# A router and two-layer transformer kernel on one core: wide feed-forward matmuls, merged routing, moved tensors

## The chip, the cores and the metric

One core of one Trainium2 chip runs the whole program. The metric is the device time of one execution in microseconds (us), the median of several runs. Five engines run programs of their own and meet at semaphores: PE (TensorE matmul; PEld is its weight load), DVE (VectorE), ACT (ScalarE), POOL (GpSimd) and SP (SyncE, which issues most of the transfers).

## What is computed

256 tokens of width 1024 go through two blocks. The first is a mixer (gated linear attention and dilated attention) and a mixture of 32 experts with two experts per token. The second has two layers, each with a feed-forward, a recurrent mixer with pooling, a cross attention and a second feed-forward. What the change touches is the routing and the four feed-forwards:

```python
g_logits = x @ w_grp + b_grp                       # 4 groups
g_idx = argmax(g_logits); g_prob = softmax(g_logits)[g_idx]
e_logits = (x @ w_exp + b_exp)[group g_idx]        # 8 experts of that group
top_v, top_i = top_k(e_logits, 2)
gate = softmax(top_v) * g_prob                     # expert g_idx * 8 + top_i
...
def swiglu(h, w1, w3, w2):                         # 1024 -> 2816 -> 1024
    return (silu(h @ w1) * (h @ w3)) @ w2
x = x + 0.5 * swiglu(rmsnorm(x, norm), w1, w3, w2)
```

## The kernel before

The program is written engine by engine, and each engine's instructions stand in a fixed order; every wait is a semaphore that another engine marks. Dense weights come from memory in 1 MB loads into a ring of 8 slots. Each load holds two chunks of 128 x 1024. ACT rounds a chunk to its high part (`round_ahead`, L1112), DVE makes the low part as the difference (`rest_ahead`, L1503), and both go to one of 5 chunk buffers. A buffer is free for chunk n+5 when PE has marked `chunk_used` for chunk n. The normalized tokens are split in the same way: `normed` (high and low, features on partitions) holds the input of a stage, the hidden activations lie in `mix_T`.

A product of two split tensors is three matmuls, high x high, high x low and low x high, that add into one PSUM bank. `three` issues them (L528, L529, L530). In the profile a matmul is written out<-moving,stationary. In `features`, which makes 128 output features by 256 tokens from one chunk, the chunk is the stationary side, and the 256 token columns move: 8 steps k of three matmuls.

`ffn(r)` runs 22 loops f; each has two such chunks (w1 and w3), whose sums lie side by side in one bank, and then the down product of the loop before, 12 matmuls of 512 columns in which the chunk moves. There are four feed-forwards, and so 88 loops. At f = 0 the sums of squares of the tokens are not yet a row; PE spreads them (`spread`, L585, inside f = 1), and DVE copies the row (`take_row`, L1527). For each f DVE does L1943 (bank times the row of inverse rms), waits for ACT's silu (L1344), L1946 (the product of the two halves), waits for ACT's rounding (L1348), and L1948 (the low part of the hidden activations, in `mix_T_lo`), after which PE may do `down(f)`:

```python
e.wait_ge(*W("chunk_used", up_chunk(n0, f, 1)))
e.tensor_tensor(tiles(up), tiles(loose[f % 4][:, :]), on_pair(row), ALU.mult)...   # L1943
e.wait_ge(*W("silu", r, f))
e.tensor_tensor(h, s, up[:, T:2 * T], ALU.mult)...                                # L1946
e.wait_ge(*W("hidden_hi", r, f))
e.tensor_tensor(hidden_split.lo[:, f % 2, :], h, hidden_split.hi[...], ALU.subtract)...  # L1948
```

The router stage comes between the mixer and the experts. PE makes the 36 logits of each of two token tiles with 24 matmuls each, into a bank each, and marks `logits` per tile. ACT writes the normalized tokens (`work`, L1275) and their high part, turned by an access pattern that steps by 8 elements (L1278); POOL makes their low part (`work_rest`, L2130). DVE's `route_tokens` goes through one tile and then through the other: most of its instructions are `settled`, which means that DVE waits on a semaphore that the instruction itself marks. The last one of the second tile (L1801) marks `routed`; PE then counts the tokens of each expert (L767), DVE's `plan_blocks` makes the places (L1813 to L1821), PE continues (L774), and then the tokens are gathered for the experts (L809). Expert weights, 192 loads of 1 MB, use the 8 ring slots and the room of the 5 chunk buffers. 13 of them are issued before the routing is known; each further one waits until the expert in its slot has been used. The experts multiply 512-column products from those slots (L832, L869).

Of the kernel before, what the change touches and what calls it, by code (L numbers as in the profile page):

```python
# [7 lines left out]
F32 = mybir.dt.float32  # L8
# [7 lines left out]
P = 128  # L16
T = 256
# [147 lines left out]
class Split:  # L165

    def __init__(self, hi, lo):
        self.hi = hi
        self.lo = lo

# [153 lines left out]
def build(nc, a, out):  # L324
    with ExitStack() as ctx:
# [6 lines left out]

        const_at = a["constants_at"]
# [13 lines left out]
        normed = split("normed_T", P, DT, T)  # L347
# [12 lines left out]
        small_split = split("w_small", P, DT, N_LOGITS + LOWRANK)  # L360
# [15 lines left out]
        banks = [ctx.enter_context(nc.psum_tensor(f"bank_{i}", [P, 512], F32)) for i in range(8)]  # L376
        y_banks, loose = banks[0:4], banks[4:8]
# [148 lines left out]
        def tensor_program(e):  # L526
# [5 lines left out]
            def features(n, out_ap, src, key=None):  # L532
# [368 lines left out]
            def extra_blocks():  # L901
                e.wait_ge(*W("planned"))
                more = e.value_load(extra_expert[0:1, EXTRA:EXTRA + 1], min_val=0, max_val=EXTRA)
                with e.If(more > 0):
                    for b in range(EXTRA):
                        e.wait_ge(*W("extra_gpsimd", "extra_hot", b))
                        if b:
                            e.wait_ge(*W("extra_vector", "extra_result", b - 1))
# [37 lines left out]
            def ffn(r):  # L946
# [152 lines left out]
        def scalar_program(e):  # L1099
# [80 lines left out]
            def mixer():  # L1180
# [4 lines left out]
                e.activation(small_split.hi[:, :, :], w_small[:, :, :], ACT.Copy).then_inc(*M("small_hi"))  # L1185
# [85 lines left out]
            def router():  # L1271
                norm("router", normed, vector("norm2_g"))
                e.wait_ge(*W("inverse_rms", "router"))
                for t in range(TT):
# [999 lines left out]
```

## Time and profile before

| | |
|---|---|
| median of 3 runs | 1982.99 us (1981.71 to 1983.73) |
| profiled execution | 1981.57 us, span 1979.8 us |
| mean granted TensorE clock | 0.965 |
| PE busy | 1805.2 us (91%), 10982 matmuls |
| DVE busy | 979.5 us (49%) |
| ACT busy | 766.5 us (39%) |
| POOL busy | 43.6 us (2%) |
| transfers | 428.32 MB, mean 216 GB/s |

Matmuls are pipelined in the trace, so one has a duration of 0.28 us though the next starts 0.12 us later. The pace of PE is read from start to start. A row of the timeline is start, duration, engine, line, operation, out<-in, and in brackets how long the engine was idle before it and what it waited for.

### The profile page before, as it was taken

The page shows a single profiled execution, that of the slowest core. Times are in us where ns is not written, and L with a number is a line of the kernel's source. Part 1 is how long each engine was busy: PE and PEld are TensorE (multiplying, and loading weights), DVE is VectorE, ACT ScalarE, POOL GpSimd, SP SyncE. Part 2 cuts the span into 40 slices and gives each one's busy share as a digit, 9 for nine tenths or more (in the row PEclk, how much of TensorE's full clock was granted, in tenths as well). Part 3 has the DMA queues.
Part 4 walks back from the last instruction along what each step waited for, and adds up shares of the span by engine and source line. Part 5 has one row for each costly group of instructions (what it writes and reads, how often), then busy time and mean ns, then how long its engine had stood idle before and what let it go on. Part 6 is the DMA issues. An engine that isn't in the chain of part 4 may idle for free.

```text
span 1979.8 us, 26369 instructions
## 1 busy us (share of the span) xinstructions
PE 1805.2 (91%) x10982; PEld 1431.6 (72%) x10982; DVE 979.5 (49%) x1398; ACT 766.5 (39%) x1122; POOL 43.6 (2%) x34
## 2 busy tenths in 40 slices
PE   7978699989898869999889999999999898989997
PEld 6846344334333369999778789998998778879996
DVE  5654311101111066566965466666656785446564
ACT  6444101001010054446345454445444644545443
POOL 0001000000000000000200000000000020000000
PEclk9977699999999989999999999999999899999999
DMA  9414199999999965554345345555555424525540
GB/s 336 138 43 149 79 421 421 421 422 421 421 421 421 410 227 192 191 186 161 107 139 180 107 150 180 184 190 170 192 191 171 151 89 155 183 88 171 183 159 32
DMA packets 194986, 428.32 MB, mean 216 GB/s; under 512 B 9888, under 2 KB 136112, under 8 KB 170288
## 3 DMA queue, kind: packets, MB, share of 16 engines
q1 hardware_dynamic: 192976, 422.92, 58.2%
q10 hardware_dynamic: 1888, 3.67, 0.5%
q8 instruction: 90, 1.47, 0.3%
q14 instruction: 32, 0.26, 0.0%
HBM read 425.51 MB, written 1.05 MB: 215 GB/s over the span
## 4 chain that ended last, share of the span: by engine, by line
PE 72%; DMA 14%; DVE 8%; ACT 3%; issue 2%; SPq 1%; DVEq 0%; ACTq 0%
PE bank L528 19%; PE bank L529 18%; PE bank L530 18%; DMA arena<-in_expert_w 13%; PE bank L832 6%; PE bank L869 2%; DVE chunk_lo L1503 2%; PE bank L602 1%; PE bank L573 1%; PE bank L809 1%; ACT chunk_hi L1112 1%; PE bank L811 1%; PE bank L1061 1%; PE bank L628 1%; PE bank L881 1%
## 5 line engine op out<-in xcount | busy, mean ns | idle before, releaser
L1503 DVE TENSOR_TENSOR chunk_lo<-arena,chunk_hi 128x1024 fp32r<-128x1024 f32 x416 | 510.6, 1253 | 267.7 <-ACT chunk_hi L1112 267.7
L528 PE MATMUL bank<-normed_T_hi,chunk_hi 128*128 128x256 f32 x1824 | 516.4, 283 | 12.7 <-DVE normed_T_lo L1534 7.3
L1112 ACT ACTIVATE chunk_hi<-arena 128x1024 fp32r<-128x1024 f32 x416 | 425.3, 1050 | 245.3 <-PE bank L530 243.3
L529 PE MATMUL bank<-normed_T_lo,chunk_hi 128*128 128x256 f32 x1824 | 512.9, 281 | 0.0
L530 PE MATMUL bank<-normed_T_hi,chunk_lo 128*128 128x256 f32 x1824 | 512.7, 281 | 0.0
L528 PEld LDWEIGHTS bank<-normed_T_hi,chunk_hi 128*128 128x128 f32 x1824 | 344.0, 189 | 19.0 <-issue 8.9
L529 PEld LDWEIGHTS bank<-normed_T_lo,chunk_hi 128*128 128x128 f32 x1824 | 344.4, 189 | 3.7
L530 PEld LDWEIGHTS bank<-normed_T_hi,chunk_lo 128*128 128x128 f32 x1824 | 344.3, 189 | 0.0
L528 PE MATMUL bank<-chunk_hi,mix_T_hi 128*128 128x512 f32 x512 | 205.5, 401 | 2.0 <-issue 1.1
L529 PE MATMUL bank<-chunk_lo,mix_T_hi 128*128 128x512 f32 x512 | 203.6, 398 | 0.0
L530 PE MATMUL bank<-chunk_hi,mix_T_lo 128*128 128x512 f32 x512 | 203.0, 397 | 0.0
L832 PE MATMUL bank<-arena,v_tok 128*64 128x512 f32 x512 | 116.3, 594 | 20.9 <-DMA arena<-in_expert_w 20.9
L832 PE MATMUL bank<-arena,q_T 128*64 128x512 f32 x512 | 116.4, 594 | 12.4 <-DMA arena<-in_expert_w 11.0
L1882 DVE TENSOR_TENSOR scratch<-scratch,bank 128x512 f32<-128x512 f32 x16 | 11.0, 688 | 228.0 <-issue 213.8
L869 PE MATMUL bank<-arena,scratch 128*64 128x512 f32 x512 | 113.4, 595 | 10.8 <-issue 10.8
L1344 ACT ACTIVATE scratch<-scratch 128x256 f32<-128x256 f32 x88 | 36.8, 419 | 222.3 <-DVE scratch L1943 222.3
L528 PEld LDWEIGHTS bank<-chunk_hi,mix_T_hi 128*128 128x128 f32 x512 | 97.3, 190 | 24.4 <-issue 2.2
L530 PEld LDWEIGHTS bank<-chunk_hi,mix_T_lo 128*128 128x128 f32 x512 | 96.8, 189 | 23.8
L529 PEld LDWEIGHTS bank<-chunk_lo,mix_T_hi 128*128 128x128 f32 x512 | 96.9, 189 | 19.0
L832 PEld LDWEIGHTS bank<-arena,v_tok 128*64 128x64 f32 x512 | 40.5, 137 | 93.9 <-issue 93.9
L832 PEld LDWEIGHTS bank<-arena,q_T 128*64 128x64 f32 x512 | 40.5, 137 | 84.8 <-issue 68.2
L869 PEld LDWEIGHTS bank<-arena,scratch 128*64 128x64 f32 x512 | 40.9, 137 | 72.8 <-issue 72.8
(312 smaller groups left out, 1930.1 us busy)
## 6 DMA issues: line engine op xcount, KB each, us to landing
arena<-in_expert_w SPq DMA_DIRECT2D x192, 1024.0 KB, 24.1
arena<-in_ffn_w SPq DMA_DIRECT2D x132, 1024.0 KB, 5.2
arena<-in_w_in SPq DMA_DIRECT2D x32, 1024.0 KB, 7.5
arena<-in_xa_wkv SPq DMA_DIRECT2D x16, 1024.0 KB, 5.4
arena<-in_w_out SPq DMA_DIRECT2D x12, 1024.0 KB, 5.2
arena<-in_xa_wq SPq DMA_DIRECT2D x8, 1024.0 KB, 5.1
arena<-in_xa_wo SPq DMA_DIRECT2D x8, 1024.0 KB, 4.9
k_T<-in_mem ACTq DMA_DIRECT2D x2, 1024.0 KB, 4.8
```

The lines of the kernel that those rows point to most:

```text
L528: e.matmul(out_ap, lhs.hi, rhs.hi, start=first, stop=False)
L529: e.matmul(out_ap, lhs.hi, rhs.lo, start=False, stop=False)
L530: return e.matmul(out_ap, lhs.lo, rhs.hi, start=False, stop=last)
L573: last = e.transpose(loose[k // 2][:, k % 2 * T + t * P:k % 2 * T + (t + 1) * P], src[:, t, k * P:(k + 1) * P], ident)
L602: last = e.matmul(bank[:, h * P:(h + 1) * P], xk[part:part + L.dk, tile * T + jt * P:tile * T + (jt + 1) * P], xq[part:part + L.dk, tile * ...
L628: last = e.matmul(bank[:, h * P:(h + 1) * P], attn[:, block, h * P:(h + 1) * P], v_tok[:, jt, h * LIN_DV:(h + 1) * LIN_DV], start=(i == 0) ...
L809: e.matmul(bank[:, :], work_split.hi[:, t, k * P:(k + 1) * P], hot_of[q % 2][:, t, :], start=(t == 0), stop=False)
L832: last = e.matmul(bank[i * SLOTS:(i + 1) * SLOTS, :], x_T[k][:, at + i * SLOTS:at + (i + 1) * SLOTS], expert_tile(pair, i, matrix, k), sta ...
L869: last = e.matmul(down_bank(pair, column)[i * SLOTS:(i + 1) * SLOTS, :], hidden_T[:, at:at + SLOTS], expert_tile(pair, i, 2, j)[:, column ...
L1112: e.activation(chunk_part(c, chunks[c % CHUNKS].hi), chunk_source(c), ACT.Copy).then_inc(*M("chunk_hi", c))
L1344: e.activation(s, scaled_up[f % 2][:, 0:T], ACT.Silu).then_inc(*M("silu", r, f))
L1503: e.tensor_tensor(lo, chunk_source(c), hi.bitcast(F32), ALU.subtract).then_inc(*M("chunk_lo", c))
```

## The change

The feed-forwards use a new `wide_features`. The high and the low part of `normed` now lie in one tensor, and for each k one matmul moves both, 512 columns, against the chunk's high part; a second one of 256 columns adds the chunk's low part times the tokens' high part. The two halves of the 512 columns are added up later, by a new DVE instruction, a reduction over pairs of elements 256 columns apart. A chunk's result fills a whole bank, so that loop f uses two of the four banks and PE waits for the reduction of loop f-2. The other dense products keep `features`.

The router's weights lie side by side as high and low part, so that 48 matmuls become 32; both token tiles share a bank and one signal. `route_tokens` handles both tiles in one pass of instructions that span the tiles, and marks `chosen` before the gates are computed; PE waits for that. ACT makes the tokens' high part straight from `resid`, and `work` later. The low part moves from POOL to DVE, ahead of the wait for the logits. `plan_blocks` counts with two instructions in place of five. `constants` (rows of 2049 elements), `vectors` and `logit_bias` are allocated last, which shifts the addresses of the tensors behind them.

```diff
+        def beside(name):
+            x = ctx.enter_context(nc.sbuf_tensor(name, [P, 2, DT, T], F32R))
+            return Split(x[:, 0, :, :], x[:, 1, :, :], x[:, :, :, :].rearrange("p s k t -> p k s t"))
...
-        constants = sb("constants", P, a["constants"].shape[1])
-        vectors = sb("vectors", P, n_vec + DT)
-        logit_bias = sb("logit_bias", P, N_LOGITS)
...
-        normed = split("normed_T", P, DT, T)
+        normed = beside("normed_T")
...
+        constants = sb("constants", P, a["constants"].shape[1])
+        vectors = sb("vectors", P, n_vec + DT)
+        logit_bias = sb("logit_bias", P, N_LOGITS)
...
+            def wide_features(n, bank, src, key=None):
+                chunk = chunks[n % CHUNKS]
+                w = Split(*(x.rearrange("p (t n) -> p t n", t=DT) for x in (chunk.hi, chunk.lo)))
+                halves = tiles(bank)
+                def high(k):
+                    return e.matmul(halves, w.hi[:, k, :], src.both[:, k, :, :], start=(k == 0), stop=(k == DT - 1),
+                                    skip_group_check=True)
+                def low(k):
+                    return e.matmul(halves[:, 0, :], w.lo[:, k, :], src.hi[:, k, :], start=False, stop=False,
+                                    skip_group_check=True)
+                e.wait_ge(*W("chunk_lo", n))
+                for k in range(DT):
+                    if key and k % 2 == 0:
+                        e.wait_ge(*W("normed_lo", key, k // 2))
+                    last = [step(k) for step in ((high, low) if k == 0 else (low, high))][-1]
+                last.then_inc(*M("chunk_used", n))
...
                 for f in range(n_f):
-                    bank = loose[f % 4]
-                    if f > 3:
-                        e.wait_ge(*W("up_scaled", r, f - 4))
+                    if f > 1:
+                        e.wait_ge(*W("up_added", r, f - 2))
                     for j in range(2):
-                        features(up_chunk(n0, f, j), bank[:, j * T:(j + 1) * T], normed, r if f == j == 0 else None)
+                        wide_features(up_chunk(n0, f, j), loose[f % 2 * 2 + j], normed, r if f == j == 0 else None)
...
                     e.wait_ge(*W("chunk_used", up_chunk(n0, f, 1)))
-                    e.tensor_tensor(tiles(up), tiles(loose[f % 4][:, :]), on_pair(row), ALU.mult).then_inc(
-                        *M("up_scaled", r, f))
+                    parts = loose_banks[:, f % 2 * 1024:(f % 2 + 1) * 1024].rearrange("p (j s t) -> p j t s", s=2, t=T)
+                    e.tensor_reduce(tiles(up), parts, AX.X, ALU.add).then_inc(*M("up_added", r, f))
+                    e.wait_ge(*W("up_added", r, f))
+                    e.tensor_tensor(tiles(up), tiles(up), on_pair(row), ALU.mult).then_inc(*M("up_scaled", r, f))
...
                 for t in range(TT):
+                    hi_and_lo = loose[0][:, 2 * t * N_LOGITS:2 * (t + 1) * N_LOGITS]
                     for k in range(DT):
-                        last = three(loose[t][:, 0:N_LOGITS], normed[:, k, t * P:(t + 1) * P], w_router[:, k, :],
-                                     k == 0, k == DT - 1)
-                    last.then_inc(*M("routing_tensor", "logits", t))
+                        x = normed[:, k, t * P:(t + 1) * P]
+                        e.matmul(hi_and_lo.rearrange("p (h n) -> p h n", h=2), x.hi, small_both[:, k, :, 0:N_LOGITS],
+                                 start=(k == 0), stop=False, skip_group_check=True)
+                        last = e.matmul(hi_and_lo[:, 0:N_LOGITS], x.lo, w_router.hi[:, k, :], start=False,
+                                        stop=(k == DT - 1), skip_group_check=True)
+                last.then_inc(*M("routing_tensor", "logits"))
                 rank = loose[2]
-                e.wait_ge(*W("routing_vector", "routed"))
+                e.wait_ge(*W("routing_vector", "chosen"))
...
                 for t in range(TT):
+                    e.activation(by_rows(work_split.hi[:, t, :]), by_columns(resid[:, t, :]), ACT.Copy,
+                                 scale=rms_of("router")[:, t:t + 1]).then_inc(*M("work_hi", t))
...
+                e.activation(one[:, :, 12:13], one[:, :, 11:12], ACT.Exp).then_inc(*M("routing_scalar", "second_exp"))
+                for t in range(TT):
                     e.activation(work[:, t, :], resid[:, t, :], ACT.Copy, scale=rms_of("router")[:, t:t + 1]).then_inc(
                         *M("work", t))
-                    e.wait_ge(*W("work", t))
-                    e.activation(by_rows(work_split.hi[:, t, :]), by_columns(work[:, t, :]), ACT.Copy).then_inc(
-                        *M("work_hi", t))
...
+                for t in range(TT):
+                    e.wait_ge(*W("work_hi", t))
+                    e.scalar_tensor_tensor(by_rows(work_split.lo[:, t, :]), by_columns(resid[:, t, :]),
+                                           rms_of("router")[:, t:t + 1], by_rows(work_split.hi[:, t, :].bitcast(F32)),
+                                           ALU.mult, ALU.subtract).then_inc(*M("work_lo", t))
+                e.wait_ge(*W("routing_tensor", "logits"))
+                settled(e.tensor_reduce(logits, loose[0][:, 0:4 * N_LOGITS].rearrange("p (t h n) -> p t n h", t=TT, h=2),
+                                        AX.X, ALU.add))
...
+                for t in range(TT):
+                    last = e.tensor_tensor(by_group(chosen[:, :, :], t), to_groups(group8, t), in_group(t), ALU.mult)
+                last.then_inc(*M("routing_vector", "chosen"))
+                e.wait_ge(*W("routing_scalar", "second_exp"))
...
-                settled(e.tensor_scalar(more, count, float(SLOTS), None, ALU.is_gt))
-                for k in range(2, T // SLOTS):
-                    settled(e.tensor_scalar(tmp, count, float(k * SLOTS), None, ALU.is_gt))
-                    last = e.tensor_tensor(more, more, tmp, ALU.add)
-                    if k < T // SLOTS - 1:
-                        settled(last)
-                last.then_inc(*M("routing_vector", "more_blocks"))
+                over = by_expert[:, 4:4 + T // SLOTS - 1]
+                settled(e.tensor_scalar(over, index[0:N_EXPERTS, 1:T // SLOTS], float(SLOTS), count, ALU.mult, ALU.is_lt))
+                e.tensor_reduce(more, over, AX.X, ALU.add).then_inc(*M("routing_vector", "more_blocks"))
...
-            def work_rest():
-                for t in range(TT):
-                    e.wait_ge(*W("work_hi", t))
-                    e.tensor_tensor(by_rows(work_split.lo[:, t, :]), by_columns(work[:, t, :]),
-                                    by_rows(work_split.hi[:, t, :].bitcast(F32)), ALU.subtract).then_inc(
-                                        *M("work_lo", t))
```

On DVE at the start of a feed-forward the instructions stand as follows before the change (`attn` holds the row of inverse rms, `scratch` the up products, `mix_T_lo` the hidden low part):

```order
L1522 TENSOR_SCALAR gate_tok<-constants,stats 128x128 x2
L1503 TENSOR_TENSOR chunk_lo<-arena,chunk_hi 128x1024 x2
L1527 COPY attn<-bank 128x256
L1943 TENSOR_TENSOR scratch<-bank,attn 128x512
L1946 TENSOR_TENSOR scratch<-scratch 128x256
L1948 TENSOR_TENSOR mix_T_lo<-scratch,mix_T_hi 128x256
```

After the change the same place on DVE reads:

```order
L1556 TENSOR_SCALAR gate_tok<-constants,stats 128x128 x2
L1537 TENSOR_TENSOR chunk_lo<-arena,chunk_hi 128x1024 x2
L1561 COPY attn<-bank 128x256
L1998 TENSOR_REDUCE scratch<-loose_banks 128x512
L2000 TENSOR_TENSOR scratch<-scratch,attn 128x512
L2002 TENSOR_TENSOR scratch<-scratch 128x256
L2004 TENSOR_TENSOR mix_T_lo<-scratch,mix_T_hi 128x256
```

The reduction stands between the copy of the row and the multiplication by it, and the multiplication now reads what the reduction wrote.

On DVE at the start of the router stage the order before is this (the routing of one tile begins at L1771; the tokens' low part isn't on this engine):

```order
L1517 RECIPROCAL stats<-stats 128x2
L1771 SCALAR_TENSOR_TENSOR scratch<-bank,stats,logit_bias 128x36
L1773 MEMSET scratch 128x8
L1774 COPY scratch<-scratch 128x4
L1775 MAX scratch<-scratch 128x8
L1776 MAX_INDEX picks<-scratch 128x8
```

With the change it is this:

```order
L1551 RECIPROCAL stats<-stats 128x2
L1812 MEMSET scratch 128x2x8
L1815 SCALAR_TENSOR_TENSOR mix_T_lo<-resid,stats,mix_T_hi 128x1024 x2
L1819 TENSOR_REDUCE scratch<-loose_banks 128x2x36
L1821 TENSOR_TENSOR scratch<-scratch,stats 128x2x36
L1823 TENSOR_TENSOR scratch<-scratch,logit_bias 128x2x32
L1824 TENSOR_TENSOR scratch<-scratch,logit_bias 128x2x4
L1825 MAX scratch<-scratch 128x8
```

The two long instructions of L1815 now stand ahead of the routing on its engine, and each routing instruction spans both tiles (2x36, 2x32).

## Rows read from the trace of the kernel before

**Rows 1.** The page: the chain of work that ended last, shares by engine.

```profile
PE 72%; DMA 14%; DVE 8%; ACT 3%; issue 2%; SPq 1%; DVEq 0%; ACTq 0%
```

**Rows 2.** Windows: length, busy PE, PEld, DVE, ACT, POOL, then PEclk, DMA share, GB/s.

```profile
715.00:890.00 175.00, 174.73 (x1247) 163.81 (x1246) 107.55 (x133) 80.28 (x108) 0.00 (x0) 1.00 0.54 178
220.00:233.00 13.00, 10.63 (x32) 7.76 (x32) 4.44 (x8) 2.90 (x5) 0.00 (x0) 0.67 0.00 1
```

**Rows 3.** Timeline of PE in one loop of the first feed-forward.

```profile
800.02 0.28 PE L529 MATMUL bank<-normed_T_lo,chunk_hi 128*128 128x256 f32 x1
...
803.45 0.39 PE L528 MATMUL bank<-chunk_hi,mix_T_hi 128*128 128x512 f32 x1
...
806.24 0.28 PE L528 MATMUL bank<-normed_T_hi,chunk_hi 128*128 128x256 f32 x1
```

**Rows 4.** Timeline of DVE in two loops of the same feed-forward.

```profile
732.79 3.50 DVE L1503 TENSOR_TENSOR chunk_lo<-arena,chunk_hi 128x1024 fp32r<-128x1024 f32 x3 [0.53 <-ACT chunk_hi L1112]
...
803.65 0.69 DVE L1943 TENSOR_TENSOR scratch<-bank,attn 128x512 f32<-128x512 f32 x1 [0.46 <-PE bank L530]
...
806.68 2.36 DVE L1503 TENSOR_TENSOR chunk_lo<-arena,chunk_hi 128x1024 fp32r<-128x1024 f32 x2 [0.52 <-ACT chunk_hi L1112]
```

**Rows 5.** Groups by line on DVE: count | busy us, mean ns | idle before.

```profile
L1503 DVE TENSOR_TENSOR chunk_lo<-arena,chunk_hi 128x1024 fp32r<-128x1024 f32 x416 | 510.6, 1253 | 267.7 <-ACT chunk_hi L1112 267.7
L1943 DVE TENSOR_TENSOR scratch<-bank,attn 128x512 f32<-128x512 f32 x88 | 60.8, 691 | 38.7 <-PE bank L530 38.6
...
L2058 DVE TENSOR_REDUCE stats<-bank 128x2 f32<-128x512 f32 x8 | 5.5, 685 | 6.3 <-PE bank L1050 6.3
```

**Rows 6.** Timeline at the start of the first feed-forward, DVE and PE.

```profile
723.99 0.42 DVE L1527 COPY attn<-bank 128x256 f32<-128x256 f32 x1 [3.24 <-PE bank L585]
...
726.53 0.43 DVE L1948 TENSOR_TENSOR mix_T_lo<-scratch,mix_T_hi 128x256 fp32r<-128x256 f32 x1 [0.48 <-ACT mix_T_hi L1348]
...
727.06 0.47 PE L528 MATMUL bank<-chunk_hi,mix_T_hi 128*128 128x512 f32 x1 [0.27 <-issue]
```

**Rows 7.** Timeline at the end of the first feed-forward, DVE and PE.

```profile
899.02 0.42 DVE L1948 TENSOR_TENSOR mix_T_lo<-scratch,mix_T_hi 128x256 fp32r<-128x256 f32 x1 [0.48 <-ACT mix_T_hi L1348]
...
899.53 0.47 PE L528 MATMUL bank<-chunk_hi,mix_T_hi 128*128 128x512 f32 x1
```

**Rows 8.** Timeline of the router stage: PE's weight loads, ACT and POOL.

```profile
185.26 0.29 PEld L528 LDWEIGHTS bank<-w_small_hi,normed_T_hi 128*128 128x128 f32 x1 [3.83 <-DVE normed_T_lo L1534]
...
189.70 0.33 PEld L528 LDWEIGHTS bank<-w_small_hi,normed_T_hi 128*128 128x128 f32 x1
...
186.67 1.15 ACT L1275 ACTIVATE k_T<-resid,stats 128x1024 f32<-128x1024 f32 x1
187.85 2.12 ACT L1278 ACTIVATE mix_T_hi<-k_T 128x1024 fp32r<-128x1024 f32 x1
...
193.25 2.85 POOL L2130 TENSOR_TENSOR mix_T_lo<-k_T,mix_T_hi 128x1024 fp32r<-128x1024 f32 x1 [0.34 <-ACT mix_T_hi L1278]
```

**Rows 9.** Timeline of the router stage: DVE's second pass and PE behind it.

```profile
201.61 0.26 DVE L1771 SCALAR_TENSOR_TENSOR scratch<-bank,stats,logit_bias 128x36 f32<-128x36 f32 x1
...
205.76 0.16 DVE L1791 RECIPROCAL scratch<-scratch 128x1 f32<-128x1 f32 x1
205.96 0.16 DVE L1792 TENSOR_TENSOR scratch<-scratch 128x1 f32<-128x1 f32 x1
...
208.17 0.19 DVE L1801 TENSOR_TENSOR gates<-scratch 128x32 f32<-128x32 f32 x1
208.41 0.64 PE L767 MATMUL bank<-chosen,constants 128*128 128x32 f32 x2 [12.72 <-DVE gates L1801]
210.32 0.23 DVE L1813 SCALAR_TENSOR_TENSOR scratch<-bank,chosen 128x64 f32<-128x64 f32 x1 [1.96 <-PE bank L770]
...
218.21 0.17 DVE L1842 TENSOR_TENSOR slot_of<-bank,scratch 128x7 f32<-128x7 f32 x1
218.29 0.15 DVE L1843 COPY gate_of_block<-bank 128x7 f32<-128x7 f32 x1
```

More of the change, by code:

```diff
@@ L165, with __init__ @@
 class Split:
-    def __init__(self, hi, lo):
+    def __init__(self, hi, lo, both=None):
         self.hi = hi
         self.lo = lo
+        self.both = both
     def __getitem__(self, at):
@@ L906, in extra_blocks @@
                         e.wait_ge(*W("extra_gpsimd", "extra_hot", b))
+                        e.wait_ge(*W("work", 1))
                         if b:
@@ L1804, in route_tokens, with column @@
-                last.then_inc(*M("routing_vector", "routed"))
-                e.wait_ge(*W("routing_vector", "routed"))
+                r, pk = by_tile(route), by_tile(picks[:, :])
+                logits, group8, top8, hot = r[:, :, 0:36], r[:, :, 36:44], r[:, :, 44:52], r[:, :, 52:56]
+                own, top2, pick1, pick2, one = (r[:, :, 56:88], r[:, :, 88:96], r[:, :, 96:104], r[:, :, 104:112],
+                                                r[:, :, 112:128])
+                def column(i, n):
+                    return one[:, :, i:i + 1].broadcast_to([P, TT, n])
@@ new lines, in route_tokens @@
+                settled(e.tensor_reduce(logits, loose[0][:, 0:4 * N_LOGITS].rearrange("p (t h n) -> p t n h", t=TT, h=2),
+                                        AX.X, ALU.add))
+                settled(e.tensor_tensor(logits, logits, rms_of("router").unsqueeze(2).broadcast_to([P, TT, N_LOGITS]),
+                                        ALU.mult))
+                e.tensor_tensor(own, logits[:, :, N_GROUPS:], bias(N_GROUPS, N_EXPERTS), ALU.add)
+                settled(e.tensor_tensor(group8[:, :, 0:N_GROUPS], logits[:, :, 0:N_GROUPS], bias(0, N_GROUPS), ALU.add))
@@ new lines, in route_tokens @@
+                for t in range(TT):
+                    last = e.tensor_tensor(by_group(logits[:, :, 0:N_EXPERTS], t), by_group(own, t), in_group(t), ALU.mult)
+                settled(last)
+                e.wait_ge(*W("routing_scalar", "group_exp"))
+                e.reciprocal(one[:, :, 10:11], one[:, :, 9:10])
+                settled(e.tensor_reduce(group8, logits[:, :, 0:N_EXPERTS].rearrange("p t (g e) -> p t e g", g=N_GROUPS),
+                                        AX.X, ALU.add))
+                e.max(top2[:, 0, :], group8[:, 0, :])
@@ new lines, in route_tokens @@
+                settled(e.max(top2[:, 1, :], group8[:, 1, :]))
+                e.tensor_tensor(one[:, :, 11:12], top2[:, :, 1:2], top2[:, :, 0:1], ALU.subtract).then_inc(
+                    *M("routing_vector", "top_difference"))
+                e.max_index(pk[:, 0, :], top2[:, 0, :], group8[:, 0, :])
+                settled(e.max_index(pk[:, 1, :], top2[:, 1, :], group8[:, 1, :]))
+                settled(e.tensor_copy(one[:, :, 0:8], pk))
+                e.tensor_tensor(pick1, among(PER_GROUP), column(0, PER_GROUP), ALU.is_equal)
@@ new lines, in route_tokens @@
+                settled(e.tensor_tensor(pick2, among(PER_GROUP), column(1, PER_GROUP), ALU.is_equal))
+                settled(e.tensor_tensor(group8, pick1, pick2, ALU.add))
+                for t in range(TT):
+                    last = e.tensor_tensor(by_group(chosen[:, :, :], t), to_groups(group8, t), in_group(t), ALU.mult)
+                last.then_inc(*M("routing_vector", "chosen"))
+                e.wait_ge(*W("routing_scalar", "second_exp"))
+                settled(e.tensor_scalar(one[:, :, 13:14], one[:, :, 12:13], 1.0, None, ALU.add))
@@ new lines, in route_tokens @@
+                settled(e.reciprocal(one[:, :, 14:15], one[:, :, 13:14]))
+                settled(e.tensor_tensor(one[:, :, 13:14], one[:, :, 14:15], one[:, :, 10:11], ALU.mult))
+                settled(e.tensor_tensor(one[:, :, 15:16], one[:, :, 13:14], one[:, :, 12:13], ALU.mult))
+                e.tensor_tensor(top8, pick1, column(13, PER_GROUP), ALU.mult)
+                settled(e.tensor_tensor(top2, pick2, column(15, PER_GROUP), ALU.mult))
+                settled(e.tensor_tensor(top8, top8, top2, ALU.add))
@@ L1807, in plan_blocks @@
+                for t in range(TT):
+                    last = e.tensor_tensor(by_group(gates[:, :, :], t), to_groups(top8, t), in_group(t), ALU.mult)
+                settled(last)
             def plan_blocks():
@@ L1810, in plan_blocks @@
                 by_expert = plan[0:N_EXPERTS, 64:128]
-                count, more, tmp, begin = (by_expert[:, i:i + 1] for i in range(4))
+                count, more, begin = (by_expert[:, i:i + 1] for i in range(3))
                 e.wait_ge(*W("routing_tensor", "counted"))
```

94 lines of the change are left out of this document (33 added, 61 removed).

## The prediction

> **What bounds the kernel now.** Start with the chain of waits [rows 1]: PE holds 72% of it, transfers 14%, DVE 8%. The shares mix stages, so the next view is the table of windows [rows 2]. In the first feed-forward PE is busy for 174.73 of 175 us at a granted clock of 1.00, DVE for 107.55, ACT for 80.28, and the transfers use 0.54 of their time: there PE's own instructions set the time, and an instruction less on PE is time saved as long as DVE keeps up. From 220 to 233 us, at the end of the routing, the transfers stand at 0.00 and 1 GB/s: the 13 expert loads that need no routing are in, and the next one waits until an expert has been used. So in the router stage every microsecond of its chain, DVE and PE in turn, delays the whole expert stage. The timelines then give the prices.
>
> **Up products.** In the loop before, a 256-column matmul follows the last one after 0.1183 us (29 steps from 800.02 to 803.45), a 512-column one after 0.2325 us (12 steps from 803.45 to 806.24) [rows 3]. Per k, three of 256 take 0.3549; one of 512 and one of 256 take 0.3508. The saving is 4.1 ns per k, times 8 k, times 2 chunks, times 88 loops: **-5.8 us**. The 512-column matmuls of these rows change their weights each time as well, so they are the nearest row. Bounds: 512 columns at 2.4 GHz, the level of a clock of 1.00, last 0.2133, so the saving is at most 23 ns per k or 33 us; if one of 512 costs two of 256, it is nothing.
>
> **The reduction.** The trace has no DVE instruction that reads 1024 elements of PSUM in steps. A reduction of 512 contiguous ones takes 685 ns, and 512 elements more cost 1253 - 691 = 562 ns [rows 5]: 1.25 us, and 0.05 for the wait on itself, as 205.76 to 205.96 minus 0.16 shows for a short one [rows 9]: 1.30 us per loop. If a step costs twice per element it is 0.69 + 3 x 0.56 = 2.37; no row of DVE here is quicker per element. I take 1.30, since the rate of 1.1 ns per element is common to L1503 and L1943, from SBUF and PSUM.
>
> Where does it lie? In the middle of a feed-forward, beside PE: DVE's chain from L1943 to its next chunk takes 806.68 - 803.65 = 3.03 us, three chunks back to back take 3.50 [rows 4], so a loop needs 6.53 before and 7.83 now, against PE's 8.48 (48 x 0.1183 + 12 x 0.2325 = 8.47), which becomes 8.40. It is covered, with 0.6 us to spare, and PE's new wait for the reduction of loop f-2 is over a loop earlier. At the start it is not: PE's down(0) starts at 727.06, with 0.27 idle before it, 0.10 after DVE's L1948 ends at 726.96, and that chain begins with the copy of the row, for which DVE had been idle for 3.24 us [rows 6]. In the new order the reduction stands behind this copy. At the end it is not either: down(21) has L1948's end at 899.44 just before it, 899.53 [rows 7], and no other matmuls are left. Two exposed places in four feed-forwards: 8 x 1.30 = **+10.4 us**. The first feed-forward's rows stand for all four.
>
> **Router.** Logits: 21 weight loads from 185.26 to 189.70 make 0.211 each [rows 8]; 32 instead of 48 end near 192.4. But DVE first makes two low parts. ACT's high parts, now from `resid`, start at 186.67 and take 2.12 each, to 190.95; the second low part comes after that. Its price on DVE lies between 1.25 (contiguous, [rows 5]) and POOL's 2.85 for the same pattern [rows 8]; 2.05, the middle, gives 193.0. From there to `chosen` I count 15 settled steps at 0.20 and some 13 that needn't settle at 0.08 (218.21 to 218.29) [rows 9]: 4.0, and 0.4 for the wider first ones, so 197.4. The second pass before, 6.75 from 201.61 to 208.36, bounds it from above, 4.0 from below. PE's count, which started at 208.41 after 12.72 idle [rows 9], starts 11.0 earlier. DVE computes the gates during PE's count (some 1.9 us beside 1.96); 0.2 may stick out. `plan_blocks` loses three settled steps: -0.4, as the reduction left costs a little more. POOL's two instructions, and ACT's `work`, which moves behind the exponentials, have nobody waiting in this stretch. Sum **-11.2 us**, bounds -7.5 (2.85 for a low part and 6.75 for the pass) and -12.2. It reaches the end undiminished, since expert loads wait for the routing [rows 2].
>
> **Memory.** The matmuls whose moving tokens lie 32 bytes off a multiple of 64 keep the pace per column of those that move an aligned chunk (0.462 and 0.454 ns) [rows 3]. Moving tensors: **0**; bounds 0 and what is inside the first term's.
>
> **Sum:** -5.8 + 10.4 - 11.2 = -6.6 on the profiled execution's 1981.57 us gives 1975.0; the median stands 1.4 above that execution, so **1976.4 us**. A measurement tells 0.2% or 4.0 us from no change.
>
> **Rivals.**
> - *The reduction becomes the bound* (slower). Reading pairs 256 columns apart costs twice per element: 2.37 + 0.05 in DVE's loop makes 2.42 + 6.53 = 8.95 us, over PE's 8.40; each loop then is 0.47 longer than before, 88 x 0.47 = 41; the exposed places add up to 8 x 2.42 = 19; minus 11.2: near 2032. It turns slower than before by over 4.0 at about 1.9 us for the reduction, where the loop just passes PE's (1.95 + 6.53 = 8.48 is 0.08 over 8.40: 88 x 0.08 = 7.0, exposed 8 x 1.95 = 15.6, less 5.8 and 11.2). For it: ACT's copy with a step of 8 elements takes 2.12 against 1.15 without [rows 8]. Against: that step is in SBUF, and the rate of DVE is 1.1 ns per element from either memory. The Trainium skill, page "Advanced Engine Details and Errata", section "PSUM Cachelines", gives lines of 8 bytes and wants every two consecutive elements contiguous, which it says of matmuls first; the reduction breaks that for each element. By that rule this rival holds, the ACT row agrees, and no row of PSUM here shows it. Chance 0.14.
> - *The weight load sets the pace* (faster). 0.1183 is 11.7 ns above 256 columns at 2.4 GHz (0.1067); if this belongs to the change of weights, 8 of 24 changes per chunk fall away: 8 x 176 x 11.7 ns = 16.5 instead of 5.8, and 1965.7. Against: at 512 columns the surplus is 19 ns, so it grows with columns [rows 3]. Chance 0.16.
> - *The router's gain comes only in part*: the tokens' low parts keep DVE past the logits, or the gather and the loads behind the routing have waits of their own. With half of the gain 1982.0, with none 1987.6. Chance 0.14, of which 0.04 beyond 0.2% slower.
> - *The exposed places are covered* (PE has work there, or the chain is shorter elsewhere): 10.4 falls away, 1966. The rows at both places speak against it. Chance 0.04.
>
> **Chances.** The forecast has 0.52; inside it the reduction at up to 1.6 us (+2.4), the router at -7.5 (+3.7) and an up saving of nothing (+5.8) carry 0.14 to within 4.0 of before. Faster: 0.38 + 0.16 + 0.04 = 0.58. Slower: 0.14 + 0.04 = 0.18. The same: 0.14 + 0.10 = 0.24. The range holds the forecast with its bounds, the fast rival and the router's: from 1965 to 1988; outside lie the reduction as the bound and the larger part of the up products' far bound, under 0.2 together.
>
> **What would show it.** Up loops of about 8.40 us from down to down; the reduction near 1.25 us; in the first feed-forward PE idle for over 1 us before down(0) and before down(21); the logits near 192.4; PE's count near 197.5; the first expert product some 11 us earlier than 233. A reduction over 1.9 us, or DVE without idle time in the loops, would make the forecast wrong on the slow side; a 512-column up matmul under 0.225 us on the fast one.

## The result, and the profile after

The changed kernel takes 1967.38 us in the median of 4 runs (1962.83 to 1968.40), 1982.73 before (4 runs). The ratio is 0.991, 95% interval 0.9898 to 0.9923: faster by 15 to 20 us. The forecast was 1976.4 us: the right way, but 6.6 us where the medians moved by 15.4. The profiled execution has a span of 1964.9 us, 14.9 less than that of before.

The page of the changed kernel, line of part 1:

```profile
PE 1785.9 (91%) x9558; PEld 1360.1 (69%) x9558; DVE 1080.1 (55%) x1467; ACT 764.8 (39%) x1121; POOL 38.1 (2%) x32
```

DVE has 100 us more to do, PE 1424 matmuls less. In the chain that ended last, PE's share goes from the 72% of [rows 1] to 70%, DVE's from 8 to 9 and ACT's from 3 to 4. The window of the first feed-forward, as in [rows 2] (columns as there):

```profile
703.50:878.50 175.00, 173.46 (x917) 148.64 (x916) 131.67 (x151) 79.13 (x107) 0.00 (x0) 0.99 0.54 178
```

PE is still full in the feed-forward, with 1.3 us more idle time than before, and the transfers still rest at the end of the routing (a share of 0.00 from 207.2 to 220.2 us).

**One loop.** The timeline of PE in the first feed-forward, as [rows 3]:

```profile
783.76 0.39 PE L536 MATMUL bank<-chunk_hi,mix_T_hi 128*128 128x512 f32 x1
...
786.48 0.39 PE L557 MATMUL loose_banks<-normed_T,chunk_hi 128*128 128x512 f32 x1
...
792.07 0.39 PE L536 MATMUL bank<-chunk_hi,mix_T_hi 128*128 128x512 f32 x1
```

A loop takes 792.07 - 783.76 = 8.31 us. The 32 up matmuls take 5.59 (forecast 16 x 0.3508 = 5.61). The 12 down matmuls, which the change doesn't touch, take 2.72, or 0.2267 each; before it was 2.79 [rows 3]. That is what the forecast had not seen.

**The reduction** is as long as forecast (1.25):

```profile
L1998 DVE TENSOR_REDUCE scratch<-loose_banks 128x512 f32<-128x1024 f32 x88 | 107.6, 1223 | 27.6 <-PE loose_banks L557 27.3
```

**Both ends of a feed-forward**, timeline of DVE and PE, against [rows 6, 7]:

```profile
712.83 0.42 DVE L1561 COPY attn<-bank 128x256 f32<-128x256 f32 x1 [3.66 <-PE bank L614]
713.28 1.22 DVE L1998 TENSOR_REDUCE scratch<-loose_banks 128x512 f32<-128x1024 f32 x1
...
716.62 0.42 DVE L2004 TENSOR_TENSOR mix_T_lo<-scratch,mix_T_hi 128x256 fp32r<-128x256 f32 x1 [0.48 <-ACT mix_T_hi L1382]
...
717.15 0.47 PE L536 MATMUL bank<-chunk_hi,mix_T_hi 128*128 128x512 f32 x1 [1.54 <-issue]
...
887.53 0.50 PE L536 MATMUL bank<-chunk_hi,mix_T_hi 128*128 128x512 f32 x1 [1.13 <-DVE mix_T_lo L2004]
```

At the start PE's idle time before down(0) rises from 0.27 to 1.54, at the end from nothing to 1.13 us before down(21). The row at the start says "issue", but the instruction that ends just before, 0.11 us earlier, is DVE's low part.

**The router stage.** Two rows of the kernel before, beside [rows 8, 9]: the ACT instruction that opens the stage, and the first expert product.

```profile
186.43 0.20 ACT L1125 ACTIVATE stats<-stats 128x2 f32<-128x2 f32 x1
...
233.02 1.51 PE L832 MATMUL bank<-arena,q_T 128*64 128x512 f32 x6
```

The changed kernel, timeline of ACT, DVE and PE:

```profile
185.66 0.20 ACT L1158 ACTIVATE stats<-stats 128x2 f32<-128x2 f32 x1
...
188.17 4.21 DVE L1815 SCALAR_TENSOR_TENSOR mix_T_lo<-resid,stats,mix_T_hi 128x1024 fp32r<-128x1024 f32 x2 [2.17 <-ACT mix_T_hi L1308]
192.30 0.29 DVE L1819 TENSOR_REDUCE scratch<-loose_banks 128x72 f32<-128x144 f32 x1
...
196.53 0.29 DVE L1851 TENSOR_TENSOR chosen<-scratch 128x32 f32<-128x32 f32 x2
...
196.88 0.64 PE L800 MATMUL loose_banks<-chosen,constants 128*128 128x32 f32 x2 [5.35 <-DVE chosen L1851]
...
220.20 2.37 PE L865 MATMUL loose_banks<-arena,q_T 128*64 128x512 f32 x10
```

The last logits end at 191.53, 0.8 us before DVE is through with the low parts (2.1 us each); the pass takes 4.52 us from 192.30 to 196.82; PE's count starts 11.5 us earlier, the first expert product 12.8. Not all of this is the change. ACT's `stats` comes 0.8 us earlier as well, so that PE's count follows it after 11.2 us where it was 22.0. The gather takes 9.8 us for 10.65, since PE's clock is granted at half for its first 4.0 us where it was 6.1; but in e2, e5, e6 and e15 below, which route as the kernel before does, the gather takes 9.35 to 9.8 us too. What is left of the change is 10.77 us up to PE's count and 0.46 from there to the gather, 11.2 us.

**Where the time went.** Start times in two traces of the same program differ by some us outside the feed-forwards, since the stretches in which PE's clock is granted at half differ (139 us of them in the profile before, 124 after). From the copy of the row to the last addition of a feed-forward (L1527 to L1920, L1561 to L1974) they hardly do: all four of them, and two traces of one kernel (e4, e12), agree within 0.06 us. This stretch is the yardstick below. The copies stand at 723.99 [rows 6] and 712.83; the last additions of the first feed-forward, before and after, end 179.9 and 179.05 us later:

```profile
901.80 2.08 DVE L1920 SCALAR_TENSOR_TENSOR resid<-bank,resid 128x512 f32<-128x512 f32 x3
...
889.84 2.04 DVE L1974 SCALAR_TENSOR_TENSOR resid<-bank,resid 128x512 f32<-128x512 f32 x3
```

| against before | first expert product | each feed-forward |
|---|---|---|
| changed kernel | -12.8 | -0.82 |
| e1, tensors moved alone | -4.1 | +0.39 |
| e2, wide products alone | +1.0 | +1.58 |
| e3, router alone | -11.7 | +0.02 |
| e4, narrow ends | -13.3 | -3.16 |
| e13, early reduction at the start | -13.1 | -2.09 |
| e14, narrow ends, other addresses | -13.5 | -3.43 |

The middle column carries a few us of this noise: without any change to the router e1 shows -4.1, e6 -1.2 and e2 +1.0.

Forecast per feed-forward: (10.4 - 5.8) / 4 = +1.15. Four times the difference, 7.9 us, is nearly the whole of the miss. Some 6 us of it are the down matmuls: twelve of them take 2.73 us for 2.80 (mean of 80 loops at full clock), in 88 loops. The rest is mostly the up products, where a step of the changed kernel takes 0.3493 us, against 0.3552 before and a forecast of 0.3508.

### The profile page after: what moved, and what is told of

Its sections match the earlier page's. It is cut to its first block, busy times and chain, and to the rows that moved or that the text cites. A ratio compares the mean times of both kernels' runs of the same rounds, so it can differ in the third digit from the quotient of the medians.

```text
span 1964.9 us, 23594 instructions
## 1 busy us (share of the span) xinstructions
PE 1785.9 (91%) x9558; PEld 1360.1 (69%) x9558; DVE 1080.1 (55%) x1467; ACT 764.8 (39%) x1121; POOL 38.1 (2%) x32
## 3 DMA queue, kind: packets, MB, share of 16 engines
q8 instruction: 79, 1.29, 0.3%
HBM read 425.51 MB, written 1.05 MB: 217 GB/s over the span
## 4 chain that ended last, share of the span: by engine, by line
PE 70%; DMA 14%; DVE 9%; ACT 4%; issue 3%; DVEq 0%; ACTq 0%; SPq 0%
PE loose_banks L557 17%; DMA arena<-in_expert_w 13%; PE loose_banks L561 8%; PE bank L536 8%; PE bank L537 7%; PE bank L538 7%; PE loose_banks L865 6%; DVE chunk_lo L1537 2%; PE loose_banks L536 2%; PE loose_banks L538 2%; PE loose_banks L537 2%; PE loose_banks L902 2%; PE loose_banks L602 1%; ACT chunk_hi L1145 1%; PE loose_banks L842 1%
## 5 line engine op out<-in xcount | busy, mean ns | idle before, releaser
L557 PE MATMUL loose_banks<-normed_T,chunk_hi 128*128 128x512 f32 x1408 | 496.8, 397 | 4.5 <-DVE normed_T L1568 4.5
L561 PE MATMUL loose_banks<-normed_T,chunk_lo 128*128 128x256 f32 x1408 | 365.5, 280 | 0.0
L557 PEld LDWEIGHTS loose_banks<-normed_T,chunk_hi 128*128 128x128 f32 x1408 | 259.0, 188 | 55.9 <-issue 5.5
L561 PEld LDWEIGHTS loose_banks<-normed_T,chunk_lo 128*128 128x128 f32 x1408 | 266.4, 189 | 15.6
L865 PE MATMUL loose_banks<-arena,v_tok 128*64 128x512 f32 x512 | 116.4, 595 | 21.1 <-DMA arena<-in_expert_w 21.1
L865 PE MATMUL loose_banks<-arena,q_T 128*64 128x512 f32 x512 | 116.4, 595 | 12.5 <-DMA arena<-in_expert_w 11.2
L902 PE MATMUL loose_banks<-arena,scratch 128*64 128x512 f32 x512 | 113.4, 595 | 10.8 <-issue 10.8
L1998 DVE TENSOR_REDUCE scratch<-loose_banks 128x512 f32<-128x1024 f32 x88 | 107.6, 1223 | 27.6 <-PE loose_banks L557 27.3
L536 PE MATMUL loose_banks<-normed_T,chunk_hi 128*128 128x256 f32 x320 | 91.4, 286 | 2.6 <-DVE normed_T L1568 2.6
L902 PEld LDWEIGHTS loose_banks<-arena,scratch 128*64 128x64 f32 x512 | 41.0, 137 | 72.6 <-issue 72.6
```

The source lines that it names most:

```text
L536: e.matmul(out_ap, lhs.hi, rhs.hi, start=first, stop=False)
L557: return e.matmul(halves, w.hi[:, k, :], src.both[:, k, :, :], start=(k == 0), stop=(k == DT - 1), skip_group_check=True)
L561: return e.matmul(halves[:, 0, :], w.lo[:, k, :], src.hi[:, k, :], start=False, stop=False, skip_group_check=True)
L865: last = e.matmul(bank[i * SLOTS:(i + 1) * SLOTS, :], x_T[k][:, at + i * SLOTS:at + (i + 1) * SLOTS], expert_tile(pair, i, matrix, k), sta ...
L902: last = e.matmul(down_bank(pair, column)[i * SLOTS:(i + 1) * SLOTS, :], hidden_T[:, at:at + SLOTS], expert_tile(pair, i, 2, j)[:, column ...
L1998: e.tensor_reduce(tiles(up), parts, AX.X, ALU.add).then_inc(*M("up_added", r, f))
```

## The experiments

Theory A after the result: the down matmuls are quicker because the moved tensors lie at other addresses. Theory B: they are quicker because the up products between them changed. Addresses are counted from the order and the sizes of the allocations: in the kernel before the chunks begin at 128 within 256 bytes, `normed` and `mix_T` at 96; in the changed kernel all at 128. The pace of a kind of matmul is the mean step between starts in the trace, stretches at half clock left out.

### One part at a time

**e1, the tensors moved alone.**

```diff
-        constants = sb("constants", P, a["constants"].shape[1])
-        vectors = sb("vectors", P, n_vec + DT)
-        logit_bias = sb("logit_bias", P, N_LOGITS)
         resid = sb("resid", P, TT, D)
...
         picks = ctx.enter_context(nc.sbuf_tensor("picks", [P, 16], U32))
+        constants = sb("constants", P, a["constants"].shape[1])
+        vectors = sb("vectors", P, n_vec + DT)
+        logit_bias = sb("logit_bias", P, N_LOGITS)
```

> The kernel before with the three odd-rowed tensors allocated last and nothing else. Theory A (addresses set PE's pace): the 512-column matmuls whose stationary side is mix_T or normed go from 0.233 to 0.227 us, and the 256-column ones that move tokens go from 0.118 to 0.120; over 1056 + 528 of the first and 4224 + 1632 of the second the two cancel, -9.8 and +9.4 us, so the time is within 2 us of before. Theory B (the paces changed because the up products did): both paces stay at 0.233 and 0.118, time within 1 us of before. The trace tells A from B, the time does not.

Paces: 0.2286 us for 512 columns with `mix_T` stationary and 0.1198 for 256 (before 0.2332 and 0.1184). Timeline of PE, twelve down matmuls in 2.74 us, where [rows 3] have 2.79:

```profile
800.01 0.40 PE L528 MATMUL bank<-chunk_hi,mix_T_hi 128*128 128x512 f32 x1
...
802.75 0.28 PE L528 MATMUL bank<-normed_T_hi,chunk_hi 128*128 128x256 f32 x1
```

Theory A holds and B falls. Ratio 0.9983, 0.9975 to 0.9992, some 3 us, a little more than expected; the feed-forwards lose 0.39 us each, and what it gains lies ahead of the experts, where e6 and e15 with the same paces gain 1.2 and 1.7; how much of it is the edit stays open.

**e2, the wide products alone.**

```diff
-                        features(up_chunk(n0, f, j), bank[:, j * T:(j + 1) * T], normed, ...)
+                        wide_features(up_chunk(n0, f, j), loose[f % 2 * 2 + j], normed, ...)
...
+                    e.tensor_reduce(tiles(up), parts, AX.X, ALU.add)
```

> The kernel before with the wide up products and the reduction alone. Theory A: down matmuls stay at 0.233, the loops gain what the up products gain, and the exposed reductions cost 8 x 1.22 = 9.8 us; if the up pair takes 0.350 as in the changed kernel that is 9.8 - 7.1 = +2.7 us. Theory B: down matmuls at 0.227 here too, so +2.7 - 6.5 = -3.8 us.

Ratio 1.0023, 1.0013 to 1.0033: slower by 3 to 7 us. The down matmuls stay at 0.2332. The wide pair takes 0.3522 us against 0.3552 for three narrow ones (mean of 80 whole loops at full clock): 3.0 ns a step saved, 1.1 us per feed-forward, and the ends cost 2.7. By itself this part of the change is a loss.

**e3, the router alone.**

```diff
-                e.wait_ge(*W("routing_vector", "routed"))
+                e.wait_ge(*W("routing_vector", "chosen"))
```

with the whole of the router's edits, and neither wide products nor moved tensors.

> The kernel before with the router's part alone. The trace of the changed kernel has PE's count 11.5 us earlier and the first expert product 12.8 earlier, of which 0.9 is an earlier rise of the granted clock in the gather. If all of it reaches the end: -11 to -13 us. If the expert loads take it back: between 0 and -5.

Ratio 0.9934, 0.9922 to 0.9947, or 11 to 15 us. In the trace the first expert product is 11.7 us earlier, and the experts' last product 11.5: it gets through the stage of loads. From ACT's `stats` to PE's count it takes 11.2 us here too.

**e4, narrow ends.** Loops 0 and 21 of each feed-forward use the three-matmul product and no reduction.

```diff
+                    narrow = (0, n_f - 1)
...
+                        if f in narrow:
+                            features(up_chunk(n0, f, j), loose[f % 2 * 2][:, j * T:(j + 1) * T], normed, ...)
```

> The changed kernel with the three-matmul products and no reduction in the first and the last loop of each feed-forward. If the reductions at both ends are exposed as forecast: 8 x 1.22 = 9.8 us less than the changed kernel, less some 0.08 x 8 = 0.6 for the narrower products: near 1958 us. If they are covered there: 1967 to 1968.

1957.0 us, ratio 0.9858, 0.9843 to 0.9873: below the interval of the changed kernel. Each feed-forward is 2.34 us shorter than in it, 9.4 us together. PE's idle time before down(0) is 0.29 us, back to what it was [rows 6].

**e13, only the start.** In loop 0 the reduction goes ahead of the copy of the row.

```diff
                     if f == 0:
...
+                        first = loose_banks[:, 0:1024].rearrange("p (j s t) -> p j t s", s=2, t=T)
+                        e.tensor_reduce(tiles(scaled_up[0][:, 0:2 * T]), first, AX.X, ALU.add).then_inc(
+                            *M("up_added", r, 0))
                         take_row(r)
```

> The changed kernel with the first loop's reduction moved ahead of the copy of the row, where DVE had been idle; the last loop as in the changed kernel. If the exposed cost lies half at each end: PE's gap before the first down product falls from 1.93 to about 0.7 us, four times 1.2, and the time is some 5 us below the changed kernel and some 5 above the one with both ends narrow: a ratio of 0.988 or 0.989. If the start isn't on the path: 0.991 as the changed kernel.

Timeline of DVE and PE at the start:

```profile
709.26 1.22 DVE L1995 TENSOR_REDUCE scratch<-loose_banks 128x512 f32<-128x1024 f32 x1 [0.40 <-PE loose_banks L557]
...
715.59 0.48 PE L536 MATMUL bank<-chunk_hi,mix_T_hi 128*128 128x512 f32 x1 [0.29 <-issue]
```

The reduction now runs in what was idle time, ahead of the copy at 712.52, and PE waits 0.29 us. Each feed-forward gains 1.27 us over the changed kernel, 5.1 in all, as expected. The ratio, 0.9869 (0.9853 to 0.9885), is lower than the 0.988 or 0.989 I had expected; the further 4 us lie outside the feed-forwards in its trace and aren't explained by the edit. Beside e12 below, both ends narrow at 0.9867, the times don't tell one exposed end from none; the feed-forward stretches do.

### What about the addresses

A tensor of unused bytes allocated ahead of another moves that one and all behind it.

**e5, 32 bytes between `normed` and `mix_T`, in the kernel before.**

```diff
+        pad = sb("pad", P, 8)
         mix_T = split("mix_T", P, DT, T)
```

> The kernel before with 32 unused bytes between normed and mix_T: mix_T and what lies behind it now begin at a multiple of 64 bytes, normed stays 32 off. If the address of the stationary tensor sets the pace of the 512-column matmuls: those on mix_T go to 0.227, those on normed stay at 0.233. If the address of the moving tokens sets that of the 256-column ones: those that move normed stay at 0.118, those that move mix_T go to 0.120. Time: 1056 x -6 ns and 384 x +1.6 ns, about -5.7 us. If the alignment isn't the cause, but where the constants lie: all paces as before, no change.

Ratio 0.9975, 0.9964 to 0.9986, about 5 us, as expected. Matmuls that move `normed` stay at 0.1183 and those that move `mix_T` go to 0.1200; `normed` stationary stays at 0.2332. The down matmuls only go part of the way, 0.2285 to 0.2307, and a feed-forward gains 0.7 us, 2.8 in all, where the expectation had some 6: that the time fits is in part luck.

**e6, 32 bytes ahead of `normed`, in the kernel before.**

```diff
+        pad = sb("pad", P, 8)
         normed = split("normed_T", P, DT, T)
```

> The kernel before with 32 unused bytes ahead of normed, so that normed and mix_T begin at multiples of 64 and the constants stay where they were. Alignment as the cause: 0.227 for all 512-column products with weights on the moving side, 0.120 for all 256-column ones, as in the run that moved the three tensors. The constants' place as the cause: 0.233 and 0.118.

0.2286 and 0.1198, as in e1, with the constants where they had been: it is the address, not the constants' place. e6, e8 and e15 were run once each, for their paces; their times (1982.42, 1972.27 and 1981.70 us) carry no argument.

**e8, `normed` 32 bytes on and `mix_T` 64, in the changed kernel.**

```diff
+        pad = sb("pad", P, 8)
         normed = beside("normed_T")
+        pad_2 = sb("pad_2", P, 8)
         mix_T = split("mix_T", P, DT, T)
```

> The changed kernel with normed 32 bytes off a multiple of 64 and mix_T at one. By the alignment theory down matmuls stay at 0.227, the 256-column products that move normed return to 0.118, the 512-column ones with normed stationary to 0.233, and the wide pair goes from 0.350 to the 0.352 of the run with the wide products alone. By the theory of the constants' place everything stays as in the changed kernel.

A miss. Down stands at 0.2338 us though `mix_T` is at a multiple of 64; products that move `normed` take 0.1167, and the wide pair 0.3485 where 0.352 was expected. The twelve down matmuls, from the first to the next up matmul:

```profile
800.50 0.40 PE L538 MATMUL bank<-chunk_hi,mix_T_hi 128*128 128x512 f32 x1
...
803.31 0.39 PE L559 MATMUL loose_banks<-normed_T,chunk_hi 128*128 128x512 f32 x1
```

2.81 us, against 2.72 in the changed kernel.

**e10, narrow ends and a smaller step.**

```diff
+        pad = sb("pad", P, 4)
         normed = beside("normed_T")
```

> The kernel with narrow first and last loops, and 16 unused bytes ahead of normed, so that normed and mix_T lie 16 bytes off a multiple of 64. If every offset from 64 bytes costs the stationary side alike, the 512-column matmuls return to 0.233 and the time is some 9 us longer (1584 x 6 ns), less 3 us if the 256-column ones return to 0.118; if a smaller unit than 64 counts, nothing changes and the time stays near 1957 us.

The allocation rounds the 16 bytes up to 32, so this is both tensors 32 on, and says nothing on smaller units. Down 0.2333, products that move `normed` 0.1169, ratio 0.9892 (0.9876 to 0.9909), some 6 us above e4.

**e11, narrow ends, `normed` 32 bytes on, `mix_T` 128**, and **e12, e4 once more** beside it.

```diff
+        pad = sb("pad", P, 8)
         normed = beside("normed_T")
+        pad_2 = sb("pad_2", P, 24)
         mix_T = split("mix_T", P, DT, T)
```

> The kernel with narrow first and last loops, with normed 32 bytes off a multiple of 128 and mix_T at a multiple of 128. If offsets within 128 bytes set the paces, and not those within 64: down matmuls 0.227 (mix_T at 0), 256-column products that move normed 0.117, wide pairs 0.3485 to 0.3495, 512-column products with normed stationary 0.233. Time against the same kernel with both at 0: 1632 x -2.9 ns, 1280 x -0.9 ns and 528 x +6 ns, about -2.7 us. If a multiple of 64 were enough, down would have stood at 0.227 where mix_T lay 64 off, and it stood at 0.234.

> The kernel with narrow first and last loops once more, unchanged, beside the variant with normed 32 bytes off: ratio to before again near 0.986.

Another miss: down at 0.2325, though `mix_T` is at a multiple of 128; ratio 0.9899 (0.9883 to 0.9916). e12 repeats e4: 0.9867 (0.9849 to 0.9885), down at 0.2274. In all kernels at 0.227 the chunks and `mix_T` begin at the same place within 256 bytes, at 128. Two runs ask whether that is the cause.

**e14, narrow ends, `mix_T` 256 bytes on and `normed` 32.**

```diff
+        pad = sb("pad", P, 8)
         normed = beside("normed_T")
+        pad_2 = sb("pad_2", P, 56)
         mix_T = split("mix_T", P, DT, T)
```

> The kernel with narrow first and last loops, mix_T 256 bytes further on (at 128 within 256 bytes, as the chunks) and normed 32 bytes further on. If the offset within 256 bytes decides: down matmuls at 0.227, 256-column products that move normed at 0.117, wide pairs near 0.349, 512-column ones with normed stationary at 0.233; the time 1 to 3 us below the same kernel with both at 128. If the place as such decides: down at 0.232 to 0.234, and the time 3 to 6 us above.

Down 0.2273, products that move `normed` 0.1167, the wide pair 0.2316 + 0.1180 = 0.3496. Each feed-forward gains another 0.27 us over e4. 1956.66 us, ratio 0.9866 (0.985 to 0.9883), not to be told from e4.

**e15, the kernel before with chunks, `normed` and `mix_T` all at 96 within 256 bytes.**

```diff
+        pad = sb("pad", P, 56)
         arena = sb("arena", P, SLOTS_OF_LOADS * UNIT)
+        pad_2 = sb("pad_2", P, 8)
         normed = split("normed_T", P, DT, T)
```

> The kernel before with its arena moved by 224 bytes and normed by another 32, so that the chunks, normed and mix_T all begin at 96 within 256 bytes. If it is the relation of the moving and the stationary address that sets the pace: 0.227 for 512 and 0.120 for 256 columns, as with all at 128. If it is the address itself: 0.233 and 0.118, as before.

Timeline of PE, the down matmuls of a loop and then the up matmuls up to the next down:

```profile
803.57 0.40 PE L530 MATMUL bank<-chunk_hi,mix_T_hi 128*128 128x512 f32 x1
...
806.32 0.28 PE L530 MATMUL bank<-normed_T_hi,chunk_hi 128*128 128x256 f32 x1
...
812.07 0.40 PE L530 MATMUL bank<-chunk_hi,mix_T_hi 128*128 128x512 f32 x1
```

Twelve down matmuls in 2.75 us, 48 up matmuls in 5.75 or 0.1198 each: the paces of e6, at an address that alone, in the kernel before, had given 2.79 and 0.1183 [rows 3]. So the token tensors' address alone doesn't set the pace; how it lies to the chunk's does. A run with the chunks moved alone is missing. So it isn't excluded that the chunk's own address has an effect too, which here just makes up for the token tensors', in both kinds of matmul at once.

| token tensor minus chunk, within 256 bytes | `mix_T` stationary, chunk moves, 512 columns | chunk stationary, `normed` moves, 256 columns |
|---|---|---|
| 0 | 0.227 to 0.229 (changed kernel, e1, e4, e6, e12, e13, e14, e15); 0.2285 to 0.2307 (e5) | 0.120 (changed kernel, e1, e4, e6, e12, e15) |
| 32 | 0.233 (e10) | 0.117 (e8, e10, e11, e14) |
| 64 | 0.234 (e8) | not tried |
| 128 | 0.232 (e11) | not tried |
| -32 | 0.233 (before, e2, e3) | 0.118 (before, e2, e3, e5) |

Products outside the feed-forwards agree. With `normed` stationary and the chunk's low part moving, 512 columns take 0.228 us at 0 (changed kernel, e1, e6, e15) and 0.233 at 32 and -32 (e8, e10, e11, e14, before). With `mix_T` moving, 256 columns take 0.120 at 0, 0.117 to 0.118 at 64 (e8) and 0.119 at 128 (e11).

The figures between 0.227 and 0.231 are means of two paces. Step by step, in the mean of 80 loops, the first five down matmuls of e1, e6 and e15 take 0.228 to 0.237 us and the last seven 0.226 to 0.227. In e5 the first nine steps lie between 0.224 and 0.239 and only the last three at 0.227; in the changed kernel and e14 only the first step is longer; in the kernel before all twelve take 0.232 to 0.235. So at equal places the same pace is reached each time, after more or fewer steps.

Left open: why equal places help one kind and hurt the other, and why the down matmuls of e5, with `mix_T` at 0 and `normed` at -32, take so many steps to reach their pace.

## Why the prediction was right or wrong

- **Memory: wrong, and the step that failed.** "Moving tensors: 0" rested on two kinds of matmul with the same pace per column, of which one was held to be well placed because its moving side, the chunk, was. But both kinds read a token tensor and a chunk, one as the stationary side and one as the moving, so both stood 32 bytes apart, and the comparison had no placed case in it. The runs show -4.6 ns per 512-column matmul in e1 and -6 in the changed kernel, and +1.5 ns per 256-column one. In the kernel before the two cancel in a feed-forward (e1: +0.39 us). With the wide products, which replace the 256-column ones, the loss is mostly gone and the gain stays: the feed-forward goes from +1.58 (e2) to -0.82, four times 2.40 = 9.6 us. The two edits are worth more together than apart, and the sum of parts couldn't show that.
- **Up products: right in kind, and the size shifted with the addresses.** Forecast 4.1 ns a step; 3.0 at the old addresses (e2). At the new ones the pair takes 0.3493 us, 5.9 ns under the narrow three of before, and 10.3 under the narrow three at the same addresses (e1, 0.3596).
- **The reduction: right.** 1.223 us against 1.25; the middle of the loop covers it; both ends don't. Two of its readings are off without weight in the sum: the wait on itself is 0.04 us by its own rows, and here (714.50 to 714.54), not 0.05; and a DVE row that is quicker per element exists, a copy of 128x512 in 0.41 us (L1569). PE's steps before the two places grew by 1.38 and 1.29 us, 10.7 in all against 10.4, and e4 and e13 give back 9.4 and 5.1.
- **Router: right.** The low parts take 2.1 us against 2.05, the pass 4.5 against 4.4. PE's count is at 196.88 against 197.5, but the stage also began 0.8 us earlier. Counted from ACT's `stats`, the gain up to the gather is 11.2 us, the forecast sum; the other 1.6 of the 12.8 in this trace are the earlier start and the clock in the gather, which the change doesn't explain. e3: 11 to 15 us against 11.2.
- **The slow rival is out.** A double cost of reading pairs 256 columns apart would have been 2.37 us. From a contiguous 512 at 685 ns [rows 5] to a stepped 1024 at 1223 ns it is 1.05 ns per element. The Trainium skill, page "Advanced Engine Details and Errata", section "PSUM Cachelines", wants every two consecutive elements contiguous; in this DVE reduction, which reads none so, no price for it shows.
- **The fast rival is out as well**: its 11.7 ns per change of weights would have made 1965.7, close to what was measured, but its sign, a 512-column up matmul under 0.225 us, isn't there: 0.234 in e2 and in the changed kernel alike. The pair saves 3.0 ns a step at the old addresses; the 10.3 at the new ones is near the rival's 11.7, but part of it is that narrow products became slower there (e1). The time alone would have passed for a proof of it.

## What to carry to other kernels

A sum of parts needs each part priced in the state that the others leave: wide products alone lost 5 us here, and gained once the operands' addresses had moved (a feed-forward goes from +0.39 us in e1 to -0.82). When an untouched instruction changes its pace, look at where its operands lie, and compare operand against operand. An instruction that is covered in the middle of a pipeline can be exposed at its first and last turn. One cure is to treat those turns apart: it makes 1957 us of 1967 here.

## What was not expected of the hardware

PE's pace depends on how the stationary and the moving tensor lie to each other within 256 bytes: 0.227 or 0.233 us for 512 columns, 0.120 or 0.117 for 256, in the opposite sense. A tensor moved by 256 bytes keeps its pace (e14, 0.2273), by 64 or 128 it doesn't (e8, 0.2338; e11, 0.2325). The Trainium skill, page "TensorE: Matmul & The Clock Gate", section "Step-by-step: what each phase is for", says that loading the next weights doesn't take read bandwidth from the running matmul. The paces here are hard to square with that: token tensors at 96 within 256 bytes go with 0.233 us beside chunks at 128 (before) and with 0.229 beside chunks at 96 (e15). That the two reads meet is an inference from this, and as said the chunks were not moved alone; no run showed the place where the reads would meet.
